# A hybrid decoder step: the first output panel accumulates in other PSUM banks, and six of its eight k-tiles move ahead in TensorE's order

### Which function is being tuned?

```python
z = x @ w_in                        # 17 panels of 128 columns and the gates
# A causal convolution, B sparse attention (nsa), C MoBA attention, D pooling
mix = concat([y_conv, o_nsa, o_moba, y_pool]) @ w_out
x = layer_norm(ALPHA * x + mix, ln1_g, ln1_b)
ff = square(relu(x @ w_up)) @ w_down
x = layer_norm(ALPHA * x + ff, ln2_g, ln2_b)
```

### Which lines change?

Panel 17 is issued in eight parts. The first stands ahead of `mpv`, the next three between `mpv` and `finm`, two behind `finm`, and the last two where the whole panel stood, behind the last msplits. It accumulates in banks 4 and 5 (pair 2) and waits for the last of the prompt's exponentials (`cexp_done` = `NC`) in place of banks 0 to 2; that wait goes to the two panels after it. `smean` waits for the evacuation of panel 17.

```diff
@@ timeline(): the last steps before the output panels
-    last = [..., (end + 12, ("backm", 0)), (end + 15.5, ("mpv", 0)), (end + 19, ("finm", 0)),
+    last = [..., (end + 12, ("backm", 0)), (end + 14, ("mm", OUT0, 0, KT)), (end + 15.5, ("mpv", 0)),
+            (end + 16, ("mm", OUT0, 1, KT)), (end + 16, ("mm", OUT0, 2, KT)), (end + 16, ("mm", OUT0, 3, KT)), (end + 19, ("finm", 0)), (end + 20, ("mm", OUT0, 4, KT)), (end + 20, ("mm", OUT0, 5, KT)),
             (end + 25, ("msplit", 6)), (end + 25, ("msplit", 7))]
...
     for i in range(OUT0, FF0):
-        tl += panel(i, [("smean", 0)] if i == OUT0 + 2 else []) + tail(0, i - OUT0)
+        step = panel(i, [("smean", 0)] if i == OUT0 + 2 else [])
+        if i == OUT0:
+            at_ = step.index(("mm", i))
+            step[at_:at_ + 1] = [("mm", i, 6, KT), ("mm", i, 7, KT)]
+        tl += step + tail(0, i - OUT0)
...
-PAIR = [1 if NACC0 <= n < NACC1 else n % 2 if n < NACCF else (0, 1, 3)[(n - NACCF) % 3] for n in range(len(ACC))]
+PAIR = [1 if NACC0 <= n < NACC1 else 2 if n == NACC1 else n % 2 if n < NACCF else (0, 1, 3)[(n - NACCF) % 3] for n in range(len(ACC))]
...
@@ acc_wait
-                if n >= NACC1 and n < NACC1 + 2:
+                if n == NACC1:
+                    pe.wait_ge(cexp_done, NC)
+                if NACC1 < n < NACC1 + 3:
                     for k in range(3):
                         pe.wait_ge(bfree[k], len(USES[k]))
...
@@ smean
                         pe.wait_ge(o_done, len(OUTS_OF))
+                        read(pe, ("mm", OUT0))
```

More of the change, by code:

```diff
@@ L261, in timeline @@
                 cols.append((at_ + 1.3, ("ao", out_of(n - 1))))
-    last = [(end, ("statm", 0)), (end + 0.1, ("combm", 0)), (end + 6.5, ("combe", 1)), (end + 8, ("combm", 1)), (end + 9.5, ("combm", 2)), (end + 12, ("backm", 0)), (end + 15.5, ("mpv", 0)), (end + 19, ("finm", 0)),
+    last = [(end, ("statm", 0)), (end + 0.1, ("combm", 0)), (end + 6.5, ("combe", 1)), (end + 8, ("combm", 1)), (end + 9.5, ("combm", 2)), (end + 12, ("backm", 0)), (end + 14, ("mm", OUT0, 0, KT)), (end + 15.5, ("mpv", 0)),
+            (end + 16, ("mm", OUT0, 1, KT)), (end + 16, ("mm", OUT0, 2, KT)), (end + 16, ("mm", OUT0, 3, KT)), (end + 19, ("finm", 0)), (end + 20, ("mm", OUT0, 4, KT)), (end + 20, ("mm", OUT0, 5, KT)),
             (end + 25, ("msplit", 6)), (end + 25, ("msplit", 7))]
```

### What did one profiled run look like?

One profiled execution on the slowest core, in us unless ns is written; L12 is line 12 of the kernel. 1 busy time (PEld: TensorE's weight loads), 2 busy tenths in 40 slices (PEclk: granted clock), 3 DMA queues, 4 the chain that ended last, 5 costly groups with the idle time before them and its releaser, 6 DMA issues.

```text
span 766.2 us, 17341 instructions
## 1 busy us (share of the span) xinstructions
PE 738.0 (96%) x6904; PEld 658.9 (86%) x6904; DVE 428.7 (56%) x740; ACT 285.0 (37%) x559; POOL 210.4 (27%) x284
## 2 busy tenths in 40 slices
PE   8999999998989999799999999999999999999997
PEld 8999989875554455499999999999999999999996
DVE  4778994665653532647865556434563355536355
ACT  5222324465563322524434554212341134324115
POOL 0000527014237761004647722001110012100434
PEclk9999999999998999989999999999999999999999
DMA  9656774388789997122333323322233322325002
GB/s 329 182 160 180 203 203 111 118 291 300 275 295 321 257 283 247 61 85 66 126 138 92 97 88 110 111 83 84 87 106 94 101 79 88 111 83 165 2 15 99
DMA packets 63980, 113.49 MB, mean 148 GB/s; under 512 B 17017, under 2 KB 36218, under 8 KB 63226
## 3 DMA queue, kind: packets, MB, share of 16 engines
q1 hardware_dynamic: 57370, 95.58, 40.1%
q0 software_dynamic: 6528, 16.78, 6.7%
HBM read 107.90 MB, written 6.52 MB: 149 GB/s over the span
## 4 chain that ended last, share of the span: by engine, by line
PE 78%; DVE 9%; DMA 5%; issue 4%; ACT 3%; POOL 1%; SPq 0%; POOLq 0%; ACTq 0%; DVEq 0%
PE psum L795 55%; PE psum L814 4%; PE psum L822 3%; PE psum L901 3%; DMA moba_lo<-in_moba_pages 2%; PE psum L935 2%; DMA moba_hi<-in_moba_pages 2%; PE psum L1099 2%; PE psum L870 1%; PE psum L1087 1%; DVE yc L1702 1%; DVE wL L1632 1%; DMA wgate<-in_w_gate 1%; DVE oxL L2056 1%; PE psum L1152 1%
## 5 line engine op out<-in xcount | busy, mean ns | idle before, releaser
L1632 DVE TENSOR_TENSOR wL<-raw,wH 128x1024 fp32r<-128x1024 f32 (+1 forms) x85 | 107.1, 1261 | 84.0 <-ACT wH L1260 83.9
L1260 ACT ACTIVATE wH<-raw 128x1024 fp32r<-128x1024 f32 (+1 forms) x87 | 88.8, 1021 | 105.8 <-PE psum L795 103.2
L795 PE MATMUL psum<-oxH,wH 128*128 128x260 f32 (+1 forms) x512 | 105.0, 286 | 0.7 <-DVE oxL L2056 0.5
L795 PE MATMUL psum<-oxH,wL 128*128 128x260 f32 (+1 forms) x512 | 103.9, 284 | 0.0
L795 PE MATMUL psum<-oxL,wH 128*128 128x260 f32 (+1 forms) x512 | 103.4, 283 | 0.0
L1594 POOL TENSOR_TENSOR hsq<-relu 128x520 f32<-128x520 f32 x32 | 33.8, 1056 | 217.9 <-ACT relu L1439 217.9
L795 PE MATMUL psum<-opH,wH 128*128 128x260 f32 x400 | 86.4, 298 | 4.8 <-DVE wL L1632 1.4
L795 PEld LDWEIGHTS psum<-oxH,wH 128*128 128x128 f32 x512 | 79.5, 189 | 2.5 <-issue 1.6
L795 PE MATMUL psum<-opH,wL 128*128 128x260 f32 x400 | 81.1, 284 | 0.0
L795 PE MATMUL psum<-opL,wH 128*128 128x260 f32 x400 | 80.8, 284 | 0.0
L795 PEld LDWEIGHTS psum<-oxL,wH 128*128 128x128 f32 x512 | 79.9, 190 | 0.0
(11 more groups left out here) (395 smaller groups left out, 1310.2 us busy)
## 6 DMA issues: line engine op xcount, KB each, us to landing
raw<-in_panels SPq DMA_DIRECT2D x88, 512.0 KB, 3.6
nsa_ring<-in_nsa_pages SPq DMA_DIRECT2D x128, 96.0 KB, 2.2
moba_hi<-in_moba_pages SPq DMA_DIRECT2D x36, 256.0 KB, 5.4
moba_lo<-in_moba_pages SPq DMA_DIRECT2D x36, 256.0 KB, 5.1
moba_hi<-in_moba_pages POOLq DMA_DIRECT2D x28, 256.0 KB, 5.0
moba_lo<-in_moba_pages POOLq DMA_DIRECT2D x28, 256.0 KB, 5.4
xres<-in_xT SPq DMA_DIRECT2D x8, 260.0 KB, 5.6
xres<-in_xT SPq DMA_DIRECT2D x1, 2080.0 KB, 8.8
```

The costliest lines, as they stand in the source:

```text
L795: last = mm(out[:, hf, 0:cols], w, x[:, k, hf * HALF:hf * HALF + cols], start=(t == 0 and j == 0), stop=(t == KT - 1 and j == 2))
L1260: fn(wtiles(0, n).rearrange("p a b -> p (a b)")[:, cols], raw[:, n % NRAW, cols], ACT.Copy).then_inc(h_done, 1)
L1632: tt(wtiles(1, n).rearrange("p a b -> p (a b)")[:, cols], raw[:, n % NRAW, cols], wtiles(0, n).rearrange("p a b -> p (a b)")[:, cols].bitc ...
```

### How long did it take before?

| | us |
|---|---|
| median of 3 runs | 766.1 (765.16 to 767.33) |
| the profiled execution | 767.92 |
| its span, first to last instruction | 766.2 |
| TensorE matmuls busy in the span | 738.0 (96%) |
| DVE busy | 428.7 (56%) |
| ACT busy | 285.0 (37%) |
| Pool busy | 210.4 (27%) |

### What was predicted before the run?

TensorE's idle waits around finm and half clock in panel 17 were taken as the bound; 2.28 us of clock plus 2.2 us of filled idleness gave 4.5 us off 766.1, so 761.6 us, range 760.2 to 764.4.

### Faster or slower?

Change in run time: -0.73%.

The changed kernel takes 762.46 us (median of 7 runs, 760.04 to 763.66); the kernel before, in its 3 runs and 4 more beside these, 767.23 us (765.16 to 768.09). The ratio is 0.9927, with a 95% interval of 0.9906 to 0.9948: 0.7% faster, about 4.8 us. The prediction was 761.6 us in a range of 760.2 to 764.4, and faster.

A forecast was written before the change was run, and what follows sets the result against it.

The forecast's parts named there:

- The sum: Panel 17 ends at 330.2 in place of 334.68, 4.5 us less: 2.28 half clock and 2.2 filled idle time.
- k-tile 0: Ahead of mpv, from 319.51 to 320.22; delays mpv and all that hangs on it by 0.39 us.
- k-tiles 1 to 3: Between mpv and finm: 2.14 us, fitting with 0.09 us to spare; at half clock they hold finm up 1.7 us.
- k-tiles 4 and 5, and the wait of 1.1 us: Behind finm, 1.43 us, ending at 327.59; then TensorE idles 1.1 us until k-tile 6's opL at 328.7.
- The two halves of the gain: Over panel 17 and the waits ahead of it: 2.28 us of half clock avoided, 2.2 us of idle time filled.
- the 2.28 us of lost clock in panel 17: Panel 17 took 7.99 us before against 5.71 at full clock; the half clock cost 2.28 us.
- the prediction's price: Each us of dense matmuls at half rate costs 0.45 us; 6.8 us cost 3.1.
- The range's lower end: 760.2 us, a gain of 5.8 us, if panel 17 was wholly at half clock before.
- Carried over: The full 4.5 us gained at panel 17 survives through panel 20's end and the chain behind it.
- Rival 1: Clock falls all the same, at k-tile 6's 1.1 us wait or earlier; gain 1.4 us, 764.7 us; chance 0.10.
- Rival 2: Filled idleness is all there is, timed executions before losing less to the clock; 763.4 us; chance 0.06.
- Rivals 3 and 4: 3: half clock takes dense panels too, 769.5 us, chance 0.02; 4: panel 17 starts only with finm, about 766, 0.02.

The follow-up runs named there:

- e4: Changed kernel with no k-tile ahead of mpv: k-tiles 0 to 2 between mpv and finm, 3 to 5 behind finm; 762.29 us, 0.9937 of before.
- the filler: Kernel before, same banks and order, plus 18 unread matmuls between mpv and finm and 6 behind finm; 765.41 us, 0.9979 of before.
- banks only: Changed kernel's new banks and waits without the early parts, panel 17 whole where it stood before; 764.48 us, 0.9966 of before.
- e3: Changed kernel with k-tiles 1 to 3 moved ahead of mpv, beside k-tile 0; 764.24 us, 0.9975 of before.
- before_b: Kernel before, unchanged, profiled a second time; median 767.04 us in the second group.
- before_c: Kernel before, unchanged, profiled a third time; median 767.43 us in the third group.
- e1_again: The banks only kernel run once more against before; 764.49 us, 0.9960 of before.
- e4_again: The kernel with no k-tile ahead of mpv, run once more beside the changed kernel; 762.61 us, 0.9946 of before.

### Why was the prediction right, and where it was not?

- **The sum.** 4.5 us were forecast for this stretch, 4.37 came (measure 15.63 to 11.26). The time was 762.46 us for 761.6. The forecast stood on a median of before of 766.1; with more runs that is 767.23, and the difference of the medians is 4.8 us.
- **k-tile 0** was to delay mpv by 0.39 us: mpv starts 1.18 us after L935 in place of 0.76, 0.42 us.
- **k-tiles 1 to 3** were to fit while DVE reduces: finm came 0.14 us after Om was ready (324.30), as before. The price for their running at half clock, 1.7 us, was met in e4.
- **k-tiles 4 and 5, and the wait of 1.1 us**: 1.20 us.
- **The two halves of the gain**, 2.3 us of clock and 2.2 us of filled idleness: the filler, with the first half alone, gained 2.09 us of the measure; the rest is 2.28. In time it is 2.9 and 2.3 us by the fitted line.
- **Mis-sized terms.** Dense matmuls behind a wait take 0.3 us more than 0.119 us each, from their start to the evacuation: k-tiles 6 and 7 took 327.46 to 329.20, 1.74 us, and not 1.43. (DVE's L1640, queued ahead of the evacuation, ended at 329.15, so little was left to gain there.) So the 2.28 us of lost clock in panel 17 were 2.0 by the panel's own start (7.99 against 5.99), as the prediction's price also has it: 4.4 us of the panel at 0.45. Against that, finm ran in 0.38 us and not 0.61, since the full clock serves it as well, which the sum left out. The range's lower end calls a gain of 5.8 us "the panel wholly at half clock before"; 48 matmuls at 0.217 us are 10.4 us, which would have been a gain of 6.9. Nothing in the result hung on it.
- **Carried over**: panel 20's evacuation kept the lead (5.50 us with the 1.13 from before L935), and so did the end of the span.

The step that was right in the result and too simple in its reason is the clock. The prediction argued from one trace that the fall of before was brought on by the 2.28 us ahead of finm and that the new order would run at 1.00. What the runs show is a share of executions. In this part of the kernel the clock falls at different places from execution to execution (318.5, 324.3, 324.7 and 325.4 us in before, 317.0, 323.1 and 323.8 in banks only, 325.8 in e3, 318.2 in e4), also after waits of 0.32 us with thin matmuls (few rows or columns, as in mpv) between them. Elsewhere it fell between 228 and 245 us in seven of thirteen profiles, near 145 us in two and at 184.5 us in one. The two near 145 us came behind a wait of 1.2 us, one of the lengths that the prediction took as harmless because one trace showed no fall after them. The rule of the Trainium skill that the prediction set aside (TensorE: Matmul & The Clock Gate, section "A second HAM failure mode: psum-queue depth-cycling"), that short idle times between groups can make the clock swing, thus fits the falls at 317 to 318.5 us and those near 145 us better than the prediction allowed, by its single trace; no run here tests that rule by itself. Against this change it did not decide: interleaving groups of k-tiles with mpv and finm left less half clock, 5.5 us in place of 13.0, since they are dense and fill the waits.

Rival 1 (the clock falls all the same) isn't false but rare: in both profiles of the changed kernel the clock is 1.00 from 316 to 336 us, and of the six profiled executions with filled waits one fell, in mpv. Behind the wait of 1.20 us itself no fall was seen in these two profiles, behind the wait of the same length near 143.5 us in two of thirteen. Where the changed kernel's executions with 10.7 us of half clock have it, no trace shows. Rival 2 (the first profile an unlucky one) falls with before_b and before_c. Rivals 3 and 4 did not occur.

What stays open: why an execution falls at 317 us and another does not, with the same code and the same waits. No run here varied that alone.

### What carries over to other kernels?

Where an engine waits on a serial chain and its next large piece needs only part of what the chain delivers, issue the ready part into the wait, sized to it: 2.14 us of k-tiles in 2.23 us of waiting cost the chain nothing, while the same three ahead of the chain cost 2.57 us of the measure, a fall of the clock included. An accumulator of its own is what makes that possible, and about half of the gain came from it alone. Price an idle stretch of TensorE at its length and the slow matmuls behind it, and read the mean clock of many executions before you take the clock of one trace for the kernel's.

### What did the runs show of the hardware?

- The mean granted clock of an execution accounts for about half of the variance in time of one and the same kernel (54% by a straight line over 29 executions of before): those with 7.6 to 9.2 us of half clock took 765.0 to 765.9 us, and those with 18.4 us 767.7 to 771.3 us.
- The half clock halves thin fp32 work as well: mpv's L1185 took 1.12 or 2.07 us, L1188 1.04 or 1.88 us, finm 0.38 or 0.63 us.
- A stretch of half clock over panel 17 lasted 6.7 to 6.8 us in the three profiles of before, where the dense matmuls came 1.3 to 1.5 us behind finm's start, 3.3 to 3.4 us in e1_banks_only, e1_again and e3_four_ahead, where they followed finm at once, and 10.2 us, from mpv on, in e4_none_ahead. That the dense matmuls end it is not shown: before_c's first stretch ended after 3.4 us, at 321.9, within mpv's thin matmuls.
- The same wait of 1.18 or 1.19 us near 143.5 us, in thirteen profiles with the same order of work up to there, was followed by a fall of the clock in two (e1_again, e4_again).
